# Moving the narrow projections of a hybrid encoder trunk into the middle of the wide ones

## The diff under test

The narrow projection moves on every engine that handles it. In Mamba it stands after the eighth of sixteen wide steps, in FoX between the query/key tiles and the value tiles. Mamba's three small activations move behind the last SiLU and its table load; FoX's `ffv[:, 3]` moves behind the last value copy. The amount of work is the same.

```diff
+NARROW_AT = 8
...
             def mamba(o):                                   # TensorE
-                pe.wait_ge(wn_split, 1 if o == 0 else 3)
-                narrow(M_H)
                 for i in range(16):
                     two_tiles("dve")
+                    if i == NARROW_AT - 1:
+                        pe.wait_ge(wn_split, 1 if o == 0 else 3)
+                        narrow(M_H)
...
             def fox():
-                pe.wait_ge(wn_split, 2)
-                narrow(R_H)
...
                 head_sums(7)
+                pe.wait_ge(wn_split, 2)
+                narrow(R_H)
                 for i in range(4):
...
             def mamba(o):                                   # VectorE
-                b = take()
-                give(V.tensor_tensor(dtv[:, 0], b[:, 0:TT * M_H].rearrange("p (t h) -> p t h", t=TT),
-                                     rowb[:, o * 32:o * 32 + 32].unsqueeze(1).broadcast_to([P, TT, M_H]), ALU.add))
                 for j in range(16):
...
+                    if j == NARROW_AT - 1:
+                        b = take()
+                        give(V.tensor_tensor(dtv[:, 0], b[:, 0:TT * M_H].rearrange("p (t h) -> p t h", t=TT),
+                                             rowb[:, o * 32:o * 32 + 32].unsqueeze(1).broadcast_to([P, TT, M_H]), ALU.add))
...
             def fox():
-                b = take()
-                give(V.tensor_tensor(ffv[:, 0], b[:, 0:TT * R_H].rearrange("p (t h) -> p t h", t=TT),
-                                     rowb[:, 128:144].unsqueeze(1).broadcast_to([P, TT, R_H]), ALU.add))
-                dve.wait_ge(dt_e, 2)
-                tell(V.scalar_tensor_tensor(out=ffv[:, 3], in0=ffv[:, 0], scalar=0.0, in1=ffv[:, 2], op0=ALU.min, op1=ALU.subtract), a_ready)
                 for i in range(8):
...
+                b = take()
+                give(V.tensor_tensor(ffv[:, 0], b[:, 0:TT * R_H].rearrange("p (t h) -> p t h", t=TT),
+                                     rowb[:, 128:144].unsqueeze(1).broadcast_to([P, TT, R_H]), ALU.add))
                 for i in range(4):
...
+                dve.wait_ge(dt_e, 2)
+                tell(V.scalar_tensor_tensor(out=ffv[:, 3], in0=ffv[:, 0], scalar=0.0, in1=ffv[:, 2], op0=ALU.min, op1=ALU.subtract), a_ready)
...
             def mamba(o):                                   # ScalarE
-                act.wait_ge(dve_free, mark[("mamba", o)][1] + 1)
-                log1p_exp(dtv)
-                if o == 0:
-                    act.wait_ge(row_landed, 16 * N_ROWS)
-                    tell(A(rowb[:, 64:128], rowb[:, 64:128], ACT.Exp), decay_ready)
...
                 silu(15)
                 log_exp_table()
+                log1p_exp(dtv)
+                if o == 0:
+                    act.wait_ge(row_landed, 16 * N_ROWS)
+                    tell(A(rowb[:, 64:128], rowb[:, 64:128], ACT.Exp), decay_ready)
...
             def fox():
-                act.wait_ge(dve_free, mark["fox"][1] + 1)
-                log1p_exp(ffv)
...
                 inv_rms(7)
+                act.wait_ge(dve_free, mark["fox"][1] + 1)
+                log1p_exp(ffv)
```

More of the change, by code:

```diff
@@ L1527, in mamba @@
                 stream(f0 + UNITS)
-                act.wait_ge(dve_free, mark[("mamba", o)][1] + 1)
-                log1p_exp(dtv)
-                if o == 0:
-                    act.wait_ge(row_landed, 16 * N_ROWS)
-                    tell(A(rowb[:, 64:128], rowb[:, 64:128], ACT.Exp), decay_ready)
                 d0 = mark[("conv", o)][1]
                 def first_taps(j):
-                    act.wait_ge(dve_full, d0 + j + 1)
-                    b = psum_dve[(d0 + j) % 2]
+                    n = d0 + j + (j >= NARROW_AT)
+                    act.wait_ge(dve_full, n + 1)
+                    b = psum_dve[n % 2]
                     for u in range(2):
@@ L1544, in silu @@
                 def silu(j):
-                    act.wait_ge(dve_free, d0 + j + 1)
+                    act.wait_ge(dve_free, d0 + j + (j >= NARROW_AT) + 1)
                     v = flat(xbcT[:, 2 * j:2 * j + 2, :])
```

## What the kernel has to compute

```python
def mamba2_mixer(h, in_w, conv_w, conv_b, dt_bias, A_log, d_skip, norm_w, out_w):
    zxbcdt = h @ in_w                                  # 1024 -> 2048 + 4096 + 32
    z, xbc, dt = jnp.split(zxbcdt, [M_D_INNER, M_D_INNER + M_CONV_DIM], axis=-1)
    xbc = jax.nn.silu(causal_depthwise_conv(xbc, conv_w, conv_b))
...
    dt = jax.nn.softplus((dt + dt_bias).astype(jnp.float32))
    A = -jnp.exp(A_log.astype(jnp.float32))
    y = ssd_chunked(xs, dt, A, Bm, Cm) + xs * d_skip[:, None]
...
def fox_mixer(h, qkvf_w, fgate_b, q_norm_w, k_norm_w, out_w):
    proj = h @ qkvf_w                                  # 1024 -> 3 * 1024 + 16
    q, k, v, f = jnp.split(proj, [d, 2 * d, 3 * d], axis=-1)
...
    log_f = jax.nn.log_sigmoid((f + fgate_b).astype(jnp.float32))
    cum = jnp.cumsum(log_f, axis=1).transpose(0, 2, 1)
```

## The kernel as it stood

| what | value |
|---|---|
| median of three runs | 2099.54 us |
| the profiled execution, its time | 2087.0 us |
| its span in the trace | 2085.3 us |
| TensorE busy | 1862.4 us, 89% |
| VectorE busy | 1365.6 us, 65% |
| ScalarE busy | 908.8 us, 44% |
| mean granted TensorE clock | 0.937 |
| narrow matmuls, start of the first to start of the last, second Mamba stage | 1594.10 to 1604.15 us |
| three small activations of the time steps, same stage | 1604.88 to 1605.80 us |
| full clock inside that stage, 1640 to 1700 us | 487 matmuls in 59.28 us busy |

### Profiler output for the unedited kernel

One profiled execution on the slowest core, in us unless ns is written; L12 is line 12 of the kernel. 1 busy time (PEld: TensorE's weight loads), 2 busy tenths in 40 slices (PEclk: granted clock), 3 DMA queues, 4 the chain that ended last, 5 costly groups with the idle time before them and its releaser, 6 DMA issues.

```text
span 2085.3 us, 35038 instructions
## 1 busy us (share of the span) xinstructions
PE 1862.4 (89%) x14646; PEld 1646.3 (79%) x14646; DVE 1365.6 (65%) x1878; ACT 908.8 (44%) x1337; POOL 47.1 (2%) x67
## 2 busy tenths in 40 slices
PE   2998987899979979869998999969997989988998
PEld 2996875799847769559986896669986987968996
DVE  5686788789662756459984334479974885564554
ACT  2466653344322221134442536344532657644542
POOL 5000000000000000010000000010000000000000
PEclk9999998899979999989997998789997999998999
DMA  7351467599704300139992330249981540453552
GB/s 272 121 177 67 139 227 262 180 353 338 253 1 162 114 3 4 43 126 348 349 345 83 101 122 1 79 146 339 347 303 41 164 140 2 155 168 124 182 199 82
DMA packets 217053, 347.26 MB, mean 167 GB/s; under 512 B 8576, under 2 KB 174032, under 8 KB 216896
## 3 DMA queue, kind: packets, MB, share of 16 engines
q1 hardware_dynamic: 215040, 344.22, 48.6%
q10 hardware_dynamic: 1600, 0.38, 0.1%
q0 software_dynamic: 256, 0.43, 0.1%
HBM read 343.95 MB, written 1.05 MB: 165 GB/s over the span
## 4 chain that ended last, share of the span: by engine, by line
PE 76%; DVE 13%; ACT 6%; issue 2%; DMA 2%; POOL 0%; ACTq 0%; DVEq 0%; POOLq 0%
PE psum_dve L398 33%; PE psum_act L398 25%; PE psum_acc L398 17%; DVE arena L999 2%; DVE w_lo L1029 2%; DVE arena L1069 1%; PE psum_act L401 1%; ACT arena L1561 1%; DVE h_lo L1084 1%; DVE x L1102 1%; DVE psum_acc L1100 1%; DMA ring<-in_ffn_w_dram 1%; DVE hT L1075 1%; ACT arena L1569 1%; DVE arena L1145 1%
## 5 line engine op out<-in xcount | busy, mean ns | idle before, releaser
L1029 DVE TENSOR_TENSOR w_lo<-ring,w_hi 128x1024 fp32r<-128x1024 f32 x424 | 503.2, 1222 | 221.5 <-ACT w_hi L1468 218.5
L1468 ACT ACTIVATE w_hi<-ring 128x1024 fp32r<-128x1024 f32 x424 | 449.9, 1061 | 302.6 <-DMA ring<-in_ffn_w_dram 116.8
L398 PE MATMUL psum_dve<-h_lo,w_hi 128*128 128x256 f32 x1216 | 344.7, 284 | 0.0
L398 PE MATMUL psum_act<-h_lo,w_hi 128*128 128x256 f32 x1088 | 311.9, 287 | 0.0
L999 DVE SCALAR_TENSOR_TENSOR arena<-ring,vcol,arena 128x512 f32<-128x512 f32 x384 | 271.4, 750 | 17.5 <-DMA arena<-in_ada_b_dram 13.9
L398 PEld LDWEIGHTS psum_dve<-h_lo,w_hi 128*128 128x128 f32 x1216 | 230.5, 190 | 0.0
L398 PE MATMUL psum_act<-h_hi_ffn,w_hi 128*128 128x256 f32 x704 | 202.9, 288 | 24.3 <-DVE h_lo L1084 17.0
L398 PEld LDWEIGHTS psum_act<-h_lo,w_hi 128*128 128x128 f32 x1088 | 209.7, 193 | 0.0
L398 PE MATMUL psum_act<-h_hi_ffn,w_lo 128*128 128x256 f32 x704 | 200.9, 285 | 0.0
L398 PE MATMUL psum_dve<-h_hi_ffn,w_hi 128*128 128x256 f32 x704 | 198.7, 282 | 0.0
L398 PE MATMUL psum_dve<-h_hi_ffn,w_lo 128*128 128x256 f32 x704 | 197.7, 281 | 0.0
(11 more groups left out here) (266 smaller groups left out, 3313.2 us busy)
## 6 DMA issues: line engine op xcount, KB each, us to landing
ring<-in_ffn_w_dram SPq DMA_DIRECT2D x132, 1024.0 KB, 6.8
ring<-in_ada_w_dram SPq DMA_DIRECT2D x96, 1024.0 KB, 6.6
ring<-in_m_in_w_dram SPq DMA_DIRECT2D x48, 1024.0 KB, 5.4
ring<-in_m_out_w_dram SPq DMA_DIRECT2D x16, 1024.0 KB, 4.9
ring<-in_r_w_rkv_dram SPq DMA_DIRECT2D x12, 1024.0 KB, 5.2
ring<-in_f_qkvf_w_dram SPq DMA_DIRECT2D x12, 1024.0 KB, 5.4
ring<-in_r_out_w_dram SPq DMA_DIRECT2D x4, 1024.0 KB, 4.9
ring<-in_f_out_w_dram SPq DMA_DIRECT2D x4, 1024.0 KB, 4.9
```

Of the source, the lines that this page charges most:

```text
L398: return nc.tensor.matmul(o, l, r, start=start, stop=stop, skip_group_check=True)
L1029: tell(V.tensor_tensor(o, raw, hi, ALU.subtract), split_ready, hold=False)
L1468: tell(A(o, raw, ACT.Copy), hi_ready)
```

## Forecast, written ahead of the run

TensorE was taken to bound all three changed stages. A 12 us clock gain was offset by 12 us of head and tail waits, with 1.5 us charged for the middle narrow runs: 2101 us, range 2090 to 2113.

## Measured

Slower: a run takes 2.7% more time than it did.

The changed kernel takes 2152.40 us (median of 4 runs, 2150.54 to 2157.14), the kernel before 2097.36 us on the same chip. The ratio is 1.0267, with a 95% interval of 1.0233 to 1.0300: 55 us slower. The forecast was 2101 us, with a range of 2090 to 2113.

A forecast was written before the change was run, and what follows sets the result against it.

The forecast's parts named there:

- The narrow run in the middle: Middle of the three changed stages: about 5.6 us at full clock, may briefly lower the clock; charged 1.5 us in all.
- a worst case: Clock falls as each middle narrow run begins, returns 3 us after it: 4.6 + 1.5 us a stage, 18 us, ending at 2118.
- the pause before the first head: FoX: gate comes behind the last value copy, so TensorE waits for it and three ScalarE copies; estimated 2 us.
- half clock shrank: Stage heads: wide tiles first cut half clock from 13.4 to 4.4 us, worth 4.0 us a stage, 12 us in all.
- the late activations: Mamba's tail: VectorE's first product with dt waits for SiLU, table load and small activations, so 3.0 us later.
- The 1.2 us wait for the first low weight at the head: Stage heads: TensorE now waits for the first low part, 1.2 us a stage, 3.7 us in all.

## Afterwards

### Why the prediction was wrong

The forecast was 2101 us, within 0.5% of before; measured were 2152.4 us against 2097.4.

**The main cause.** In FoX the moved narrow run, 48 matmuls of 16 columns for the forget gates, stands right ahead of the value tiles, 384 matmuls of 128 columns that project the attention's values. The granted clock fell from 1.00 to 0.50 (2.4 to 1.2 GHz) 2.9 us into the narrow run, while TensorE was busy without a gap, and the value tiles did not bring it back. They took 84.6 us to the first attention head in place of 43.2, and the heads behind them 93.1 us at half clock in place of 76.6. These 57.9 us, less 3.1 us gained elsewhere in the stage, make the FoX stage 275.4 us in place of 220.6; the medians differ by 55. With FoX left as it was and only the Mamba stages changed, the ratio to before was 1.0033. With 48 matmuls of 256 columns, whose results nobody reads, added between the narrow run and the value tiles, the value tiles took 45.4 us and the ratio to before fell from 1.0267 to 1.0069, with more work in the kernel. With the narrow run put among the 256-column query/key steps instead, its half clock ended after about 10 us and the value tiles again ran at full clock.

**The second cause, inside the same stage.** FoX's gate is now finished after the last value copy, so TensorE stands still for 2.4 us before the first head. With the narrow matmuls back at the head of the stage and only this late gate left, the ratio was 1.0103, against 1.0033 with FoX untouched: the clock fell in the pause and the heads ran at 0.50 all the way, 93.1 us in place of 79.9. When the pause was filled with 24 matmuls of 256 columns whose results nobody reads, the ratio went back to 1.0000. In the changed kernel the clock is at half before this pause, so the two causes overlap; with the gate late but nothing else moved, the FoX stage takes 240.4 us, and the other 35.0 us of its 275.4 come with the place of the narrow run. How long the heads would take behind slow value tiles with an early gate was not tried.

**The step of the prediction that failed** is "The narrow run in the middle, about 5.6 us at full clock, may pull the clock down for a moment; I charge 1.5 us in all." That the run could do so was seen, and a worst case was priced: the clock back 3 us after the run, 18 us in all, 2118 us. That price took over what the wide tiles do at Mamba's head, where the clock does come back about 3 us after the narrow run. It was not asked what follows the narrow run in FoX. The diff said so (the value tiles), and the trace before held their form, 128 columns. It also showed, later in the same stage, heads that stayed at 0.50 from about 1283 us until the output projection. What the runs showed in place of the step: half clock for 188 us, from 1213.7 to 1401.5, through all value tiles and heads; 35.0 of the stage's 54.8 us came with the narrow run's place. A second term failed in the same way: the pause before the first head was charged as a wait of 2 us. It was 2.4 us long, close to that, but alone it cost about 15 us (1.0103 against 1.0033), since the clock that it lost was not in the sum.

The page "TensorE: Matmul & The Clock Gate" of the Trainium skill says, in "What's actually happening", that the default state is throttled and activity releases the throttle, judged by how busy the engine was of late. The trace agrees in the two levels, 0.50 and 1.00. It differs if busy is read as having no gaps: from 1215 to 1300 us TensorE had none and stayed at 0.50.

**What held.** At the head of the second Mamba stage, half clock shrank from 13.4 to 5.4 us (forecast: to 4.4). At its tail VectorE waited 3.07 us for the late activations (forecast 3.0). The Mamba stages came out even, 305.9 and 280.7 us against 306.1 and 280.7, as forecast, though by luck: two terms were off and roughly cancelled. The 1.2 us wait for the first low weight at the head did not come about: that unit was already split, the first wide matmul started 0.65 us before the split of the narrow weight, and the 1.3 us for which TensorE had waited there before were saved. And the fall in the middle, charged at 0.5 us a stage, lasted 6.8 us in the second stage, which at 0.213 in place of 0.12 us a matmul costs by estimate 6.8 x 0.44 = 3.0 us; in the first it lasted 3.4 us, by the same estimate 1.5.

### What to carry to other kernels

When a short run of small matmuls is moved, look at the clock on both sides of its new place and at the form of the work that follows it: in front of 256-column work the half clock ended after 3.4 to 10.2 us here, in front of 128-column work and light heads it lasted 188 us. The same goes for a pause of 2.4 us ahead of work that is itself light; if it can't be removed, it may be worth filling. Price a lost clock by the whole stretch until the next dense work, not by the run that lost it.

### What the runs showed of the hardware

- TensorE's granted clock fell with the engine continuously busy, 2.9 us into 48 matmuls of 16 columns, and it stayed at 0.50 through 82 us of unbroken 128-column matmuls. Yet in the kernel before the same 128-column tiles ran 43 us at 1.00. So the same work ran at either level, by the level at which it began: it kept the clock and did not raise it. The profiles of the seven changed kernels hold 18 narrow runs that began at 1.00. The clock fell 2.5 to 5.7 us after the start of each, and came back after 3.4 to 10.2 us in the 17 with 256-column matmuls behind them; in the one with 128-column matmuls behind it, it came back after 188 us.
- In all four kernels whose value tiles ran at full clock up to an unfilled pause of 2.4 to 2.6 us, the clock was lost ahead of the attention heads or in their first microsecond; in one it fell 0.8 us after the pause began, so its full length was not needed. Inside the heads of the kernel before, pauses of 1.6 and 1.1 us did not lose it. When the pause was filled, the heads kept full clock until about 1279 us, some 15 us; in the kernel before, about 30 us (1253 to 1283).
- A matmul of 128 columns was hardly shorter than one of 256: 0.112 against 0.119 us from start to start at full clock, 0.213 us for both at half clock. The value projection as 192 matmuls of 256 columns took 27.7 us to the first head, part of it at half clock and 2.6 us of it waiting, against 43.2 us for 384 of 128 columns at full clock.
- The RWKV stage, whose code never changed, took 318.6 us in the profiled run of before and 331.3 us in that of the changed kernel, with a granted clock of 0.94 against 0.67 in the stretch from 740 to 770 us. Why is open; among the 19 runs of before on one chip the times differ by up to 22 us (2086.5 to 2108.9).
